# Input parts kept by token tile, and stream loads begun in the order in which places come free

**Trace summary.** The page is one execution under the profiler, slowest core; times in us unless marked ns, Lnnn a source line. Parts: engine busy times, 40 slices in busy tenths (PEclk is TensorE's granted clock), DMA queues, the critical chain, the costliest instruction groups (busy, mean ns, idle before and its releaser), DMA issues.

```text
span 431.5 us, 5538 instructions; the slowest of 8 cores (424.6 to 431.5 us)
## 1 busy us (share of the span) xinstructions
PE 397.1 (92%) x2056; PEld 263.7 (61%) x2056; DVE 240.5 (56%) x394; ACT 195.7 (45%) x326; POOL 49.0 (11%) x56
## 2 busy tenths in 40 slices
PE   5899999999899899999999799999999999997764
PEld 5699857788688655588888678767533343331110
DVE  2764997979956821699999698797220030000001
ACT  3752458422375642677877587876301040101000
POOL 0005029524213100000000000011000010000000
PEclk9699999999999999999999999999999999999998
DMA  7959389950069999999999999999999999999971
GB/s 185 324 171 300 118 252 314 334 197 0 2 210 306 335 336 277 301 319 301 339 309 313 348 324 339 298 343 336 354 323 339 330 331 297 343 332 339 314 278 31
DMA packets 33705, 120.20 MB, mean 279 GB/s; under 512 B 4231, under 2 KB 4359, under 8 KB 33677
## 3 DMA queue, kind: packets, MB, share of 16 engines
q1 hardware_dynamic: 33678, 119.85, 86.3%
HBM read 119.57 MB, written 0.26 MB: 278 GB/s over the span
## 4 chain that ended last, share of the span: by engine, by line
PE 53%; issue 19%; DVE 11%; SPq 7%; DMA 7%; ACT 2%; POOLq 0%; POOL 0%; DVEq 0%; ACTq 0%
PE ps L1556 8%; PE ps L1549 7%; PE ps L1557 7%; PE ps L1558 7%; SPq L418 7%; DMA rows_gained<-in_gains 5%; DVE low L928 3%; DMA raw<-in_stream 2%; PE ps L1404 2%; PE ps L1393 2%; PE ps L1394 2%; PE ps L1395 2%; PE ps L1475 2%; PE ps L1405 2%; PE ps L1406 2%
## 5 line engine op out<-in xcount | busy, mean ns | idle before, releaser
L928 DVE TENSOR_TENSOR low<-raw,whi 128x1024 fp32r<-128x1024 f32 x89 | 104.6, 1221 | 18.9 <-ACT whi L492 18.0
L492 ACT ACTIVATE whi<-raw 128x1024 fp32r<-128x1024 f32 x101 | 101.7, 1055 | 15.0 <-DMA raw<-in_stream 9.6
L1549 PE MATMUL ps<-raw,y_own 128*64 128x512 f32 x240 | 54.2, 597 | 1.6 <-DVE y_own L1274 0.9
L1556 PE MATMUL ps<-whi,yhi 128*128 128x512 f32 x112 | 45.6, 407 | 2.0 <-DVE low L928 1.6
L1557 PE MATMUL ps<-low,yhi 128*128 128x512 f32 x112 | 43.8, 391 | 0.0
L1558 PE MATMUL ps<-whi,ylo 128*128 128x512 f32 x112 | 43.8, 391 | 0.0
L826 POOL TENSOR_TENSOR rst<-stat,half 128x1 f32<-128x1 f32 x9 | 5.9, 660 | 264.9 <-DVE stat L1221 121.4
L1549 PEld LDWEIGHTS ps<-raw,y_own 128*64 128x64 f32 x240 | 16.3, 137 | 32.2 <-issue 29.6
L835 POOL TENSOR_TENSOR low<-raw,whi 128x1024 fp32r<-128x1024 f32 x12 | 28.5, 2393 | 41.0 <-ACT whi L492 40.8
L1549 PE MATMUL ps<-raw,hid_own 128*64 128x512 f32 x88 | 23.6, 611 | 9.0 <-DMA raw<-in_stream 8.1
L1393 PE MATMUL ps<-whole_hi,whi 128*128 128x512 f32 (+1 forms) x80 | 29.9, 374 | 0.5 <-DVE conv_acc L1075 0.5
(11 more groups left out here) (295 smaller groups left out, 680.4 us busy)
## 6 DMA issues: line engine op xcount, KB each, us to landing
raw<-in_stream SPq DMA_DIRECT2D x219, 512.0 KB, 14.4
xT<-in_x_cols SPq DMA_DIRECT2D x4, 512.0 KB, 10.8
rows_gained<-in_gains SPq DMA_DIRECT2D x2, 512.0 KB
h<-in_x SPq DMA_DIRECT2D x1, 512.0 KB, 10.2
ws<-in_w_s SPq DMA_DIRECT2D x1, 512.0 KB, 12.0
pad<-in_key_pad SPq DMA_DIRECT2D x1, 256.0 KB, 16.9
out_h<-h SPq DMA_DIRECT2D x2, 128.0 KB, 2.3
cols_t<-in_cols SPq DMA_DIRECT2D x1, 134.0 KB, 2.4
```

Of the source, the lines that this page charges most:

```text
L492: nc.scalar.activation(whi[:, hi_slot(k), :], raw_tiles[raw_slot(k)][:], ACT.Copy).then_inc(hi_done, 1)
L928: V_.tensor_tensor(low_tiles[raw_slot(k)][:], raw_tiles[raw_slot(k)][:], whi[:, s, :].bitcast(f32), ALU.subtract).then_inc(lo_done, 1)
L1549: last = T.matmul(ps[HALF * hf:HALF * hf + HALF, bank, :], operands[hf], raw_tiles[raw_slot(k)][:, 512 * hf:512 * hf + 512], start=first, ...
L1556: T.matmul(o, y[0], w_hi, start=first, stop=False)
```

**Timings so far.**

- median of 3 runs: 430.6 us (430.39 to 432.6)
- the profiled execution: 434.21 us, span of its slowest core 431.5 us
- TensorE busy: 397.1 us (92%)
- VectorE, ScalarE, GpSimd busy: 240.5, 195.7, 49.0 us
- DMA: 120.20 MB, mean 279 GB/s over the span
- stream units: x219, 512.0 KB each, median 14.4 us from issue to landing
- the small load `cols_t`, 134.0 KB: 2.4 us from issue to landing
- chain that ended last: PE 53%, issue 19%, DVE 11%, SPq (load queue) 7%, DMA 7%

**Computes.**

```python
for layer in range(2):
    y = rms_norm(h, gains[0])
    if layer % 2 == 0:
        y = attn_ssm_mixer(y, ev_w_in, ev_w_out, ...)   # q, keys, values, gates, z, xbc, dt = split(y @ w_in)
    else:
        y = chunked_gmlp(y, od_w_in, ..., od_w_out)
    h = h + rms_norm(y, gains[1])
    y = (silu(rms_norm(h, gains[2]) @ w_gate) * (... @ w_up)) @ w_down      # hidden width 2816
    h = h + rms_norm(y, gains[3])
```

**Modification.**

1. `whole_hi` and `whole_lo` are laid out by token tile: [P, token tile, KT, 128] where they were [P, KT, 512]. The products that take all tokens read each operand as four (the C units as two) pieces of 128 columns.
2. Of the eight places in that memory six (tiles 0 to 2, high and low) now come ahead of the two places in `whi`, two (tile 3) after them. The loads into tiles 0 and 1 wait for the last XBC unit (`unit_used` at `U_C`), those into tile 2 for the last C unit (`U_Z`).
3. The queue issues the units `U_SPLIT` to `first_y + Y_EARLY - 1`, nine in number, ahead of `U_GU0` to `U_SPLIT - 1`, which still wait for the last Z unit.
4. ScalarE and VectorE split three down units before they take the transposed products of the last gate/up chunk; before, they took the transposed products first.

```diff
+Y_EARLY = 2 * OWN
...
-    whole_hi, whole_lo = at("whole_hi", [P, KT, SEQ], f32r), at("whole_lo", [P, KT, SEQ], f32r)
-    unit_at += [w_at + i * UNIT for i in range(W_KEPT)] + [y_at + i * UNIT for i in range(Y_SLOTS)]
+    whole_hi, whole_lo = at("whole_hi", [P, TT, KT, P], f32r), at("whole_lo", [P, TT, KT, P], f32r)
+    tiles_at = [y_at + part * KT * SEQ + t * UNIT for t in range(TT) for part in range(2)]
+    unit_at += tiles_at[:Y_EARLY] + [w_at + i * UNIT for i in range(W_KEPT)] + tiles_at[Y_EARLY:]
...
+            first_y = U_OUT0 + R_SLOTS + W_LATE
...
                 elif u == U_C:
                     sp.wait_ge(sq_summed, 1)
+                elif u == first_y:
+                    sp.wait_ge(unit_used, U_C)
+                elif u == first_y + 2 * (TT // 2):
+                    sp.wait_ge(unit_used, U_Z)
                 elif u == U_GU0:
                     sp.wait_ge(unit_used, U_OUT0)
...
-            for u in range(R_SLOTS, first_turn):
+            for u in (*range(R_SLOTS, U_GU0), *range(U_SPLIT, first_y + Y_EARLY), *range(U_GU0, U_SPLIT),
+                      *range(first_y + Y_EARLY, first_turn)):
...
             def rows_hi(k0, n):
 
                 for r in range(n - 2):
+                    if r == 3:
+                        transposed_hi(GU0[-1])
                     hi(k0 + r + W_LATE)
 
             boundary(0, U_GU0)
             chunks(GU0, U_GU0, 0, ACT.Silu, 256)
-            transposed_hi(GU0[-1])
             rows_hi(U_DN0, FT)
...
-                V_.scalar_tensor_tensor(whole_lo[:, kt, :], xT[:, kt, :], next_gain[:, 3, kt:kt + 1],
-                                        whole_hi[:, kt, :].bitcast(f32), ALU.mult, ALU.subtract).then_inc(whole_lo_done, 1)
+                V_.scalar_tensor_tensor(whole_lo[:, :, kt, :], by_tile(xT[:, kt, :]), next_gain[:, 3, kt:kt + 1],
+                                        whole_hi[:, :, kt, :].bitcast(f32), ALU.mult, ALU.subtract).then_inc(whole_lo_done, 1)
...
-            def column_unit(k, out_ps, tokens):
+            def column_unit(k, out_ps, first_tile=0):
 
+                out_ps = by_tile(out_ps)
                 ready(k)
                 for kt in range(KT):
                     w_hi, w_lo = parts(k, slice(kt * P, kt * P + P))
-                    y_hi, y_lo = whole_hi[:, kt, tokens], whole_lo[:, kt, tokens]
+                    y_hi, y_lo = whole_hi[:, first_tile:, kt, :], whole_lo[:, first_tile:, kt, :]
```

More of the change, by code:

```diff
@@ L329, in build, with by_tile @@
         own = slice(OWN * P, SEQ)
+        def by_tile(ap):
+            return ap.rearrange("p (t n) -> p t n", n=P)
         halo = slice(OWN * P - HALO, SEQ)
-        last_half = slice(SEQ // 2, SEQ)
         B_KEYS, B_ROW = (7, 0), 4
@@ L507, in whole_high @@
                 act.wait_ge(xt_loaded[kt // 2], 16)
-                nc.scalar.activation(whole_hi[:, kt, :], xT[:, kt, :], ACT.Identity,
+                nc.scalar.activation(whole_hi[:, :, kt, :], by_tile(xT[:, kt, :]), ACT.Identity,
                                      scale=next_gain[:, 3, kt:kt + 1]).then_inc(whole_hi_done, 1)
@@ L1303, in gate_up @@
                     lo(k + 3)
-                transposed_lo(numbers[-1], hidlo[:, tile_at(numbers[-1]), :], hidhi[:, tile_at(numbers[-1]), :], P)
             def own_chunks(numbers):
@@ L1332, in rows_lo @@
                 for r in range(n - 3):
+                    if r == 3:
+                        tail = GU0[-1]
+                        transposed_lo(tail, hidlo[:, tile_at(tail), :], hidhi[:, tile_at(tail), :], P)
                     lo(k0 + r + W_LATE)
@@ L1400, in wide_unit @@
                 ready(k)
-                tok = slice(t * P, t * P + P)
                 for i, kt in enumerate(kts):
                     w_hi, w_lo = parts(k, slice(i * width, (i + 1) * width))
-                    T.matmul(out_ps, whole_hi[:, kt, tok], w_hi, start=(kt == 0), stop=False)
-                    T.matmul(out_ps, whole_hi[:, kt, tok], w_lo, start=False, stop=False)
-                    last = T.matmul(out_ps, whole_lo[:, kt, tok], w_hi, start=False, stop=(kt == KT - 1))
+                    T.matmul(out_ps, whole_hi[:, t, kt, :], w_hi, start=(kt == 0), stop=False)
+                    T.matmul(out_ps, whole_hi[:, t, kt, :], w_lo, start=False, stop=False)
+                    last = T.matmul(out_ps, whole_lo[:, t, kt, :], w_hi, start=False, stop=(kt == KT - 1))
                 return last
@@ L1420, in first_columns @@
                 w_hi, w_lo = parts(U_KC + y, slice(kt * P, kt * P + P))
[L1421 to L1424, removed]
+                o = by_tile(ps[:, 5 + y, :])
+                T.matmul(o, w_hi, whole_hi[:, :, kt, :], start=(kt == 0), stop=False)
+                T.matmul(o, w_hi, whole_lo[:, :, kt, :], start=False, stop=False)
+                return T.matmul(o, w_lo, whole_hi[:, :, kt, :], start=False, stop=(kt == KT - 1))
             pe.wait_ge(consts_made, 1)
@@ L1457, in _ @@
                     pe.wait_ge(v_out, TT)
-                column_unit(U_KS + kind, ps[:, B_KEYS[kind], :], slice(0, SEQ)).then_inc(unit_used, 1)
+                column_unit(U_KS + kind, ps[:, B_KEYS[kind], :]).then_inc(unit_used, 1)
             pe.wait_ge(decay_dve, DA_DONE)
@@ L1494, in xbc @@
                     pe.wait_ge(cmp_dve, CMP_OUT)
-                tokens = slice(0, SEQ) if j < 6 else last_half
                 n = SEQ if j < 6 else SEQ // 2
-                column_unit(U_XBC + j, ps[:, xbc_bank(j), 0:n], tokens).then_inc(unit_used, 1)
+                column_unit(U_XBC + j, ps[:, xbc_bank(j), 0:n], 0 if j < 6 else TT // 2).then_inc(unit_used, 1)
             def scores(j):
```

**After the run.** Faster: a run takes 0.81% less time than it did.

The kernel is 0.8% faster: the ratio to the kernel before is 0.9919 (95% interval 0.9894 to 0.9943), which on 430.7 us, the median of the kernel before beside most of the runs below, is 3.5 us (2.5 to 4.6). The profiled execution took 429.08 us, the span of its slowest core (core 7) is 426.3 us, where it was 434.21 and 431.5 us.

The account below looks back on a forecast made before the run. The weight stream was taken to set the end, after TensorE leads until about 175 us. From 430.6 us, 5.5 us of surviving lead and 0.5 us for an earlier place were subtracted, giving about 424.8 us, range 421 to 428.5.

Parts of the forecast that it names:

- The end is the end of the stream: From 122 us on the weight stream never rests, at about 320 GB/s; in the last 50 us TensorE idles between landing units.
- Nine units can move into the hole, most of the lead is lost at 175 us, for want of a place: Nine units fill 92 to 122 us, moving 14.7 us of stream; 9 us turn into a new hole around 175 us.
- 5.5 us survive at the boundary: At the first boundary the queue still holds about 5.5 us of older work, so 5.5 us of the 14.7 us lead survive.
- TensorE frees that place perhaps 0.5 us earlier: The place that the next load awaits, freed when gate/up unit 4 has been used, comes perhaps 0.5 us earlier.
- Behind it the lags are longer again, so nothing more is lost: After the stop around 175 us, longer lags mean that no more of the surviving lead is lost.
- The down units' parts save at most a wait that isn't on the path: Down units' parts split ahead of the transposes save TensorE at most a wait off the path; no term in the sum.
- Strided operands cost nothing: Operands read as strided pieces of 128 columns should cost nothing.
- the way to a slower kernel: Pieces or fuller DMA slow the first 120 us by some 3 us, new holes reach 8 us deeper: about 433 us; slower: 0.05.

**Why the prediction was right in its direction and too large in its size.**

The main cause of the 3.5 us is a pair. Loads start up to 30 us earlier, but of nine units' worth (4.72 MB) little is still a lead after the first layer boundary: after 190 us 1.07 MB, or 3.3 us at 0.324 MB per us, and about 0.6 MB, or 2 us, when the kernels are compared from the moment at which the next place comes free. And that lead reaches the end in full only because the same change makes TensorE some 4 us earlier from the down units on (74.1 us for a stretch that took 78.4). With the early loads alone the kernel gains 2.2 us, with the new order of splits alone 0.5 us, with both 3.5 us; in the mean span of a core, which scatters less, it is 0.9, 0.5 and 2.4 us. With three units issued early in place of nine the pair stands clear of the intervals: 1.5 us (ratio 0.9942 to 0.9990) without the new order, 4.5 us (0.9863 to 0.9928) with it.

- **"The end is the end of the stream."** Held. In the mean of the cores the span follows what is left to load after 350 us: 22.40 MB and 426.1 us before, 21.23 MB and 423.6 us after. From 190 to 350 us the stream runs at 324 GB/s per core. The Trainium skill, HBM Reference, in its table of bandwidths, gives an effective 358 GB/s per core; the trace stays about a tenth under that, with all eight cores loading.
- **"Nine units can move into the hole, most of the lead is lost at 175 us, for want of a place."** Held, and it is the centre of the case. On core 7 the DMA share is 0.27 and 0.32 in 175 to 180 and 180 to 185 us, where the queue had been full (1.03 and 1.00 on core 2 of the kernel before), and all cores have reached the same unit at 175 us. With only three units issued early, and no new layout, the same lead was left after 190 us (73.19 MB left, against 73.10), and with the new order of splits added the kernel gained 4.5 us (ratio 0.9895, 0.9863 to 0.9928). The other six units, and the layout by token tile that makes room for them, bring nothing that can be measured here.
- **"5.5 us survive at the boundary."** This is the term of the sum that was too large, in two ways. It was read from one load on core 2, behind which the queue was the fullest: there it held 2.0 MB, or 6.2 us, when the next place came free, but 1.47 MB, or 4.5 us, in the mean of the cores (0.9 MB on the emptiest). And it took what the queue held for the lead. The load issued into the empty queue did land as early as assumed (3.7 us for the assumed 1.6 + 2), but the stream was not at speed at once: in the first 4 us a core moved 0.68 MB, where it had moved 1.28, and 10 us after the issue the lead was 0.59 MB, or 1.8 us. After 190 us it is 1.07 MB, or 3.3 us, in the profiled executions, with 0.3 MB of scatter between executions. The stop brings all cores to the same unit, so the cores furthest behind gain most: the most that a core had left after 190 us was 75.44 MB and is 73.71, the least was 72.88 and is 72.66.
- **"TensorE frees that place perhaps 0.5 us earlier."** Can't be told. The first load after the stop is issued at 180.1 us in the mean of the cores, where it was 181.6; but two kernels without the early start have 180.3 and 180.5 us, so executions scatter by more than this term.
- **"Behind it the lags are longer again, so nothing more is lost."** Nothing more was lost (1.07 MB less to move after 190 us, 1.17 MB less after 350 us), but not for that reason. With the early loads alone the queue ran short again, at 305 to 320 us (277 to 295 GB/s by core, against 318 to 339 in the full change), and moved 0.67 MB less between 250 and 350 us than the full change. The kernel before already had this hole on its cores 3, 4, 5 and 7 (273 to 303 GB/s), so its stream ran short once more behind 122 us.
- **"The down units' parts save at most a wait that isn't on the path."** Wrong for this pair of changes. Alone the new order gains 0.5 us (ratio 0.9988, 0.9968 to 1.0007), so for the kernel before it was nearly true. But the wait of 2.8 us also lets the granted clock fall to 0.50 for some microseconds on most cores, so that TensorE is 3.0 to 4.6 us later at 305 us, and once the stream is ahead it runs short there. Transposes put into the wait kept the clock at 1.00 and brought 0.39 of the 0.67 MB back.
- **"Strided operands cost nothing."** Held: the matmuls that read the high part of the input in pieces of 128 columns take 394 ns before and after for 512 columns and 295 ns for 256, and with the early start taken away from the changed kernel its ratio was 0.9981 (0.9960 to 1.0002). So the way to a slower kernel, by which the pieces or the fuller DMA hold up the first 120 us, did not come about.
- **The forecast of 424.8 us** is about 3 us too low, against 427.9 us. (Its own terms, 430.6 - 5.5 - 0.5, give 424.6.) The lead behind the boundary was 1.8 to 3.3 us and not 5.5; the second hole, which the forecast left out, was closed by the part of the change that it had priced at nothing. The two misses offset each other in part, and that they did is luck.

What stays open: why three early units with the new order came out at 4.5 us and all nine at 3.5 us, or whether they differ at all (the intervals overlap; the mean span of a core is 3.5 us shorter than before with three and 2.4 us with nine); and how much of the gain of the pair is the wait and how much is the clock, as with transposes in the wait the kernel gained 2.4 us (0.9919 to 0.9971), which is not told apart from the 2.2 us without them.

**What to carry to other kernels.**

Loads moved into a hole of the queue are a lead, and a lead lives only until the next point where no place is free; its size there is at most what the queue still held at that point, less what an emptied queue loses in starting again, and it should be read on every core, not on the slowest one. When two engines take turns at the limit, price a pair of changes as a pair: each removes the stop that would eat the other's gain. An idle stretch of TensorE costs more than its length if the clock falls after it.

**What the runs showed of the hardware.**

A wait of 2.8 us was enough for the granted clock of TensorE to fall to 0.50 (1.2 GHz) just after work had begun again, on 17 of 24 cores, and with the same wait the other seven kept 1.00; 22 transposes of the identity inside the wait kept all eight cores of that run at 1.00. And a load of 512 KB, which is 1.6 us at the stream's rate, landed 3.2 to 3.8 us after issue on the eight cores of the changed kernel, whose queues were empty, and 6.6 to 10.0 us after issue on those of the kernel before, whose queues were not; in the 4 us after issue into the empty queue a core moved 0.68 MB, where a queue that still held work moved 1.28 MB.
